# A gated four-branch encoder block on one core: reordered head pairs, a shorter reciprocal square root, and a last stage in groups of four tiles

## The diff under test

It has six parts.

- In a head pair ScalarE takes the tanh of a gate tile behind the next high part of the probabilities, where it took it before that part.
- The first pair's output (scaling, high part, low part, and the gate tile at its end) is moved from the end of that pair to behind the first and second maxima and exponents of the second pair. Two rotation steps of branch C are moved into branch B's first pair.
- Branch D transposes and splits each head's keys ahead of its queries, where the queries came first.
- `root` is one third-order step and one Newton step (nine small instructions in all) where it was three Newton steps (ten). EPS is added inside the first copy of the squares for the two norms behind a projection, where it was a step of its own.
- `spread` is a transpose of the broadcast factor where it was a matmul with the identity.
- In the last stage VectorE scales four tiles with one instruction, and GpSimd and VectorE add two tiles with one; of the last half GpSimd adds four tiles and VectorE four. Two tiles are stored with one DMA, those that VectorE adds from ScalarE's queue.

```diff
@@ -108,7 +108,7 @@
 for _b in BR:
-    TURN += dict(D=[("latent", c) for c in range(3)] + [(x, h) for h in range(4) for x in ("Dq", "Dk")],
+    TURN += dict(D=[("latent", c) for c in range(3)] + [(x, h) for h in range(4) for x in ("Dk", "Dq")],
                  B=["Bv0", "Bv1"], C=[("C", c) for c in range(3)]).get(_b, [])
...
@@ -120,7 +120,7 @@
-LAST_DVE = 5
+LAST_GROUP = 4
 KEPT0 = dict(post_mix=0, post_ffn=len(OUT_TILES))
...
@@ -135,7 +135,7 @@
     SPLIT += dict(D=[("latent", c) for c in range(3)] + [("V", "D", t) for t in range(NT)]
-                  + [(x, h) for h in range(4) for x in ("Dq", "Dk")],
+                  + [(x, h) for h in range(4) for x in ("Dk", "Dq")],
                   A=["Aq0", "Aq1", "Ak0", "Ak1"] + [("V", "A", t) for t in range(NT)],
...
@@ -514,16 +516,13 @@
-            for d in range(KD):
-                sp.wait_ge(x_pool, d + 1)
-                sp.dma_start(out[:, d, HALVES[0]], x[:, d, HALVES[0]]).then_inc(stored, 16)
-            for d in [*range(LAST_DVE - 1), *range(LAST_DVE, KD), LAST_DVE - 1]:
-                if d < LAST_DVE:
-                    sp.wait_ge(x_done, at(L - 1, 4 * KD, 2 * KD + d + 1))
-                else:
-                    sp.wait_ge(x_pool, KD + d - LAST_DVE + 1)
-                sp.dma_start(out[:, d, HALVES[1]], x[:, d, HALVES[1]]).then_inc(stored, 16)
-            sp.wait_ge(stored, 2 * 16 * KD)
+            for i, d in enumerate(range(0, KD, 2)):
+                sp.wait_ge(x_pool, i + 1)
+                sp.dma_start(out[:, d:d + 2, HALVES[0]], x[:, d:d + 2, HALVES[0]]).then_inc(stored, 16)
+            for i, d in enumerate(range(LAST_GROUP, KD, 2)):
+                sp.wait_ge(x_pool, KD // 2 + i + 1)
+                sp.dma_start(out[:, d:d + 2, HALVES[1]], x[:, d:d + 2, HALVES[1]]).then_inc(stored, 16)
+            sp.wait_ge(stored, 16 * KD)
...
@@ -571,10 +570,12 @@
                 if l == L - 1:
-                    for half, tiles in enumerate((range(KD), range(LAST_DVE, KD))):
-                        for i, d in enumerate(tiles):
-                            pool.wait_ge(scaled, at(l, 4 * KD, 2 * KD + KD * half + i + 1))
-                            pool.tensor_tensor(x[:, d, HALVES[half]], x[:, d, HALVES[half]], kept_h[:, d, HALVES[half]], ALU.add).then_inc(x_pool, 1)
+                    for half, tiles in enumerate((range(0, KD, 2), range(LAST_GROUP, KD, 2))):
+                        cols = HALVES[half]
+                        for d in tiles:
+                            group = d // LAST_GROUP if half == 0 else KD // LAST_GROUP
+                            pool.wait_ge(last_scaled, group + 1)
+                            pool.tensor_tensor(x[:, d:d + 2, cols], x[:, d:d + 2, cols], kept_h[:, d:d + 2, cols], ALU.add).then_inc(x_pool, 1)
...
@@ -649,6 +650,8 @@
                     pe.wait_ge(mix_factor, at(l, 1, 1))
+                elif n[0] == "spread" and (l, n[1]) == (L - 1, "post_ffn"):
+                    pe.wait_ge(last_scaled, (n[2] + 1) * KD // LAST_GROUP)
                 elif n[0] == "spread":
...
@@ -690,7 +693,7 @@
                 for tt in (2 * name[1], 2 * name[1] + 1) if name[1:] else range(NT):
-                    mm = pe.matmul(turn[t % 2][:, P * tt:P * tt + P], view(r_out[:, tt:], [[0, P]]), ident, start=True, stop=True)
+                    mm = pe.transpose(turn[t % 2][:, P * tt:P * tt + P], view(r_out[:, tt:], [[0, P]]), ident)
                 mm.then_inc(turn_done, 1)
             def gate_steps(l, b, point):
@@ -904,12 +907,12 @@
                 for h in range(4):
-                    for i, (name, tm, count) in enumerate((("Dq", dq_tm, 4), ("Dk", dk_tm, 3))):
+                    for i, (name, tm, count) in enumerate((("Dk", dk_tm, 3), ("Dq", dq_tm, 4))):
                         pe.wait_ge(latents, at(l, 4, count))
...
                 for j in range(2):
-                    wait_split(l, ("Dk", 2 * j + 1))
+                    wait_split(l, ("Dq", 2 * j + 1))
                     head_pair(l, "D", j)
...
@@ -1185,15 +1188,20 @@
-            def output_high(l, b, j):
+            def cross_odd(l, b, j):
...
+            def output_high(l, b, j):
...
                 hi(l, ("o", b, j), dst, src)
+                if (b, j) != ("B", 1):
+                    gate_tanh(l, b, gate_point(b, 2 * j, 12))
             def head_pair(l, b, j):
@@ -1201,6 +1209,8 @@
                     exponent(l, b, odd, t)
+                    if (j, t) == (1, 0):
+                        output_high(l, b, 0)
                     for n in gates_after(b, t):
...
@@ -1209,15 +1219,17 @@
                                        ACT.Copy).then_inc(share_wide, 1)
-                    gate_tanh(l, b, gate_point(b, even, 4 + i))
+                    if i:
+                        gate_tanh(l, b, gate_point(b, even, 3 + i))
                     if i == SHARE_AFTER + 1:
...
                         act.activation(share(j), turn[TURN_AT[("share", b, j)] % 2][:, :], ACT.Copy).then_inc(share_kept, 1)
-                output_high(l, b, j)
-                if (b, j) != ("B", 1):
-                    gate_tanh(l, b, gate_point(b, even, 12))
+                gate_tanh(l, b, gate_point(b, even, 11))
+                cross_odd(l, b, j)
+                if j:
+                    output_high(l, b, j)
...
@@ -1261,14 +1273,14 @@
                     value_parts(l, "D", t, view(kv[:, :, HD:P], [[2 * P, 2], [P, 2], [1, HD]]))
-                for n in range(6):
+                for n in range(5):
                     gate_tanh(l, "D", n)
                 for h in range(4):
+                    wait_turn_done(l, ("Dk", h))
+                    hi(l, ("Dk", h), kd_hi[0:DQK, h, :], turn[TURN_AT[("Dk", h)] % 2][0:DQK, :])
                     wait_turn_done(l, ("Dq", h))
                     hi(l, ("Dq", h), qd_hi[0:DQK, h, :], turn[TURN_AT[("Dq", h)] % 2][0:DQK, :], DQK ** -0.5)
-                    wait_turn_done(l, ("Dk", h))
-                    hi(l, ("Dk", h), kd_hi[0:DQK, h, :], turn[TURN_AT[("Dk", h)] % 2][0:DQK, :])
-                for n in range(6, 14):
+                for n in range(5, 14):
                     gate_tanh(l, "D", n)
...
@@ -1368,6 +1380,9 @@
                     keep(l, "post_ffn", KD)
+                    for i, d in enumerate(range(0, LAST_GROUP, 2)):
+                        act.wait_ge(last_added, i + 1)
+                        act.dma_start(out[:, d:d + 2, HALVES[1]], x[:, d:d + 2, HALVES[1]]).then_inc(stored, 16)
                     break
...
@@ -1423,18 +1438,22 @@
             def root(l, n, last=None, first=0, at_work=None):
-                v, y, t = (r[:, first:first + n] for r in (r_in, r_out, r_tmp))
+                v, y, t, p = (r[:, first:first + n] for r in (r_in, r_out, r_tmp, tiny[:, 76:100]))
                 if at_work is not None:
-                    v, t = at_work[:, first:first + n], at_work[:, 64 + first:64 + first + n]
+                    v, t, p = at_work[:, first:first + n], at_work[:, 64 + first:64 + first + n], t
                 step(l, dve.tensor_scalar(y.bitcast(I32), v.bitcast(I32), -0.5, float(0x5F3759DF), ALU.mult, ALU.add))
-                for i in range(3):
-                    step(l, dve.scalar_tensor_tensor(out=t, in0=v, scalar=-0.5, in1=y, op0=ALU.mult, op1=ALU.mult))
-                    step(l, dve.tensor_tensor(t, t, y, ALU.mult))
-                    e = dve.scalar_tensor_tensor(out=y, in0=t, scalar=1.5, in1=y, op0=ALU.add, op1=ALU.mult)
-                    if i == 2 and last is not None:
-                        e.then_inc(last, 1)
-                    else:
-                        step(l, e)
+                step(l, dve.tensor_tensor(t, v, y, ALU.mult))
+                step(l, dve.tensor_tensor(t, t, y, ALU.mult))
+                step(l, dve.tensor_scalar(p, t, 0.375, -1.25, ALU.mult, ALU.add))
+                step(l, dve.tensor_tensor(t, p, t, ALU.mult))
+                step(l, dve.scalar_tensor_tensor(out=y, in0=t, scalar=1.875, in1=y, op0=ALU.add, op1=ALU.mult))
+                step(l, dve.scalar_tensor_tensor(out=t, in0=v, scalar=-0.5, in1=y, op0=ALU.mult, op1=ALU.mult))
+                step(l, dve.tensor_tensor(t, t, y, ALU.mult))
+                e = dve.scalar_tensor_tensor(out=y, in0=t, scalar=1.5, in1=y, op0=ALU.add, op1=ALU.mult)
+                if last is not None:
+                    e.then_inc(last, 1)
+                else:
+                    step(l, e)
             def sum_square(l, name, m):
@@ -1442,7 +1461,7 @@
                 if m == 0:
-                    dve.tensor_copy(sc["sum"][:, :], sc["sq"][:, 0, :]).then_inc(summed, 1)
+                    dve.tensor_scalar(sc["sum"][:, :], sc["sq"][:, 0, :], EPS * DM / P, None, ALU.add).then_inc(summed, 1)
                 else:
...
@@ -1464,7 +1483,8 @@
                 v = turn[t % 2][:, a:a + n]
-                step(l, dve.tensor_scalar(v, v, EPS, None, ALU.add))
+                if name[0] in IN0:
+                    step(l, dve.tensor_scalar(v, v, EPS, None, ALU.add))
```

(48 more changed lines are left out.)

## The computation

```python
def rms_norm(x, g):
    return x * lax.rsqrt(jnp.mean(x * x, axis=-1, keepdims=True) + EPS) * g

def hybrid_mixer(xn, ...):
    proj = xn @ w_in                      # queries, keys, values, latents, gate logits
    o_a, o_b, o_c = ...                   # 4 heads of 64 each; softmax(q k^T * scale + bias) v
    qd = (rms_norm(dcq, d_qn) @ d_wq)     # 4 heads of 96, the last 32 rotated
    kvd = (rms_norm(dckv, d_kvn) @ d_wkv) # 4 heads of 64 key features (32 rotated ones added), 64 values
    o_d = dense_block_attention(qd, kd, kvd[..., D_NOPE:], 96 ** -0.5)
    y = jnp.einsum('bsnc,ncd->bsnd', branches, w_branch)
    merged = jnp.sum(sigmoid(gate_logits) * y, axis=2)
    return merged @ w_out

for l in range(2):
    x = x + rms_norm(hybrid_mixer(rms_norm(x, ln_pre_mix[l]), ...), ln_post_mix[l])
    gu = rms_norm(x, ln_pre_ffn[l]) @ ffn_w_gu[l]
    x = x + rms_norm((silu(gu[..., :D_FF]) * gu[..., D_FF:]) @ ffn_w_down[l], ln_post_ffn[l])
```

## The kernel as it stood

| | us |
|---|---|
| median of 3 runs | 1724.72 (1723.7 to 1724.93) |
| the profiled execution's own time | 1726.28 |
| its span | 1724.4 |
| TensorE (PE) busy | 1678.4 (97%) |
| GpSimd busy | 1096.2 (64%) |
| VectorE (DVE) busy | 829.4 (48%) |
| ScalarE (ACT) busy | 464.6 (27%) |
| last sum-of-squares matmuls (L672) begin, take | 1711.40, 0.61 |
| first of VectorE's eleven small steps behind them begins | 1712.05 |
| the eleventh begins, takes | 1714.04, 0.16 |
| last add of VectorE (L1529) begins, takes | 1720.65, 0.42 |

### One profiled run, no edit

How to read it: one execution, slowest core, us unless ns; L and a number is a source line. 1 busy time by engine, 2 the same in 40 slices (tenths; PEclk the granted TensorE clock), 3 DMA queues, 4 the chain that set the end, 5 groups by cost and what they waited for, 6 DMA issues and landing times. The chain is left out here.

```text
span 1724.4 us, 22190 instructions
## 1 busy us (share of the span) xinstructions
PE 1678.4 (97%) x8614; PEld 1403.5 (81%) x8614; DVE 829.4 (48%) x1527; ACT 464.6 (27%) x1063; POOL 1096.2 (64%) x1216
## 2 busy tenths in 40 slices
PE   7999999999999999999999999999999999999997
PEld 6778787777898888888977787977778988888886
DVE  6654558654566444300266535576554564443002
ACT  3441422434251111100244415134342411111000
POOL 8635557454679777677675365564536797766774
PEclk9999999999999999999999999999999999999998
DMA  5213222221213222222332131221122222222222
GB/s 213 74 49 110 65 95 74 74 73 50 98 52 120 98 98 98 82 94 92 115 116 74 49 121 51 98 74 53 70 74 74 99 98 98 98 98 75 101 93 74
DMA packets 27464, 151.42 MB, mean 88 GB/s; under 512 B 3611, under 2 KB 6939, under 8 KB 13504
## 3 DMA queue, kind: packets, MB, share of 16 engines
q1 hardware_dynamic: 23600, 141.22, 22.8%
q10 hardware_dynamic: 3760, 8.78, 1.6%
HBM read 147.88 MB, written 4.70 MB: 88 GB/s over the span
## 5 line engine op out<-in xcount | busy, mean ns | idle before, releaser
L540 POOL TENSOR_SCALAR w_hi<-raw 128x512 fp32r<-128x512 f32 (+3 forms) x576 | 365.8, 644 | 601.4 <-DMA raw<-stream 601.2
L544 POOL TENSOR_TENSOR w_lo<-raw,w_hi 128x512 fp32r<-128x512 f32 (+3 forms) x576 | 711.4, 1245 | 0.0
L590 PE MATMUL work<-h_hi,w_hi 128*128 128x512 f32 (+1 forms) x576 | 218.5, 379 | 1.3 <-DVE h_lo L1403 1.0
L591 PE MATMUL work<-h_lo,w_hi 128*128 128x512 f32 (+1 forms) x576 | 217.3, 377 | 0.0
L592 PE MATMUL work<-h_hi,w_lo 128*128 128x512 f32 (+1 forms) x576 | 217.3, 377 | 0.0
L709 PE MATMUL main<-h_hi,w_hi 128*128 128x512 f32 x512 | 208.7, 408 | 0.0
L709 PE MATMUL main<-h_lo,w_hi 128*128 128x512 f32 x512 | 207.2, 405 | 0.0
L709 PE MATMUL main<-h_hi,w_lo 128*128 128x512 f32 x512 | 205.8, 402 | 0.0
L590 PE MATMUL work<-act_hi,w_hi 128*128 128x512 f32 (+1 forms) x396 | 145.0, 366 | 0.0
L591 PE MATMUL work<-act_lo,w_hi 128*128 128x512 f32 (+1 forms) x396 | 144.7, 365 | 0.0
L592 PE MATMUL work<-act_hi,w_lo 128*128 128x512 f32 (+1 forms) x396 | 144.7, 365 | 0.0
(11 more groups left out here) (282 smaller groups left out, 3193.9 us busy)
## 6 DMA issues: line engine op xcount, KB each, us to landing
raw<-stream SPq DMA_DIRECT2D x106, 1024.0 KB, 4.8
raw<-stream SPq DMA_DIRECT2D x32, 704.0 KB, 3.9
raw<-stream SPq DMA_DIRECT2D x4, 832.0 KB, 4.5
x<-x_in ACTq DMA_DIRECT2D x4, 512.0 KB, 11.7
t_line<-t_first ACTq DMA_DIRECT2D x2, 1024.0 KB
rpb<-rpb_line ACTq DMA_DIRECT2D x32, 64.0 KB, 2.9
out<-x SPq DMA_DIRECT2D x16, 128.0 KB, 1.7
bias_b<-t_line ACTq DMA_DIRECT2D x2, 768.0 KB, 4.4
```

Of the source, the lines that this page charges most:

```text
L540: pool.tensor_scalar(w_hi[:, slot, parts[q]], raw[:, slot, parts[q]], 1.0, 0.0, ALU.mult, ALU.add).then_inc(piece_hi, 1)
L544: e = pool.tensor_tensor(w_lo[:, slot, part], raw[:, slot, part], w_hi[:, slot, part].bitcast(F32), ALU.subtract)
L590: pe.matmul(dst, a_hi, b_hi, start=first, stop=False, **kw)
L591: pe.matmul(dst, a_hi, b_lo, start=False, stop=False, **kw)
```

## A guess before measuring

TensorE was taken as the bound, busy 1678.4 of 1724.4 us. Spread 3.5, end 2.2, head pairs 3.0 and keys with root 0.3 sum to 9.0, from 1724.7 to 1715.7, shaded to 1716.3; range 1710.5 to 1720.5.

## On the chip

The kernel now needs 1.3% less time.

The changed kernel took 1701.12 us (median of 4 runs, 1700.64 to 1702.5) where the kernel before took 1724.21: a ratio of 0.9869, 95% interval 0.9856 to 0.9881. That is 23 us faster, outside the forecast's range of 1710.5 to 1720.5 and well over twice the forecast gain.

What follows compares the result with a forecast made beforehand.

Steps and rivals of the forecast that it cites:

- the term for the head pairs: Attention head pairs: tanh behind the high part and moved output take some 40 per cent of TensorE's waits; 3 us net.
- What the moved work would give back: Head pairs: scaling and rotations now among the maxima give back something of the gain, leaving 3 us net.
- the way to 1728 us: Gate tile and output among second pair's maxima delay scores, over 1 us in eight pair changes; about 1728; slower 0.03.
- Keys ahead of queries: Branch D's keys first, counted together with the shorter root elsewhere: 0.3 us gained.
- The spread as a transpose: Spread: 32 one-record transposes take about 5 us against 9.7 for 64 matmul records; 4.7 us removed, 3.5 outside the end.
- The end: Behind the last matmul: shorter root 0.4, spread 0.5, scaling and adds 1.3, together 2.2 us; DMA tail of 3.3 unchanged.

## Review

### Why the prediction was wrong: the waits in the attention branches were mis-sized

**The main cause of the outcome.** The kernel became 23 us faster because TensorE no longer waits inside the attention branches for ScalarE and VectorE, which had the same work to do but did something less urgent first. With the tanh, the first pair's output, branch C's rotation and the order of queries and keys all put back, the kernel took 1719.56 us where the changed one took 1700.86: some 18 of the 23 us (18.7 between these medians, which are from two rounds of runs, 18.3 between the traces, matmul by matmul). Half of it is the tanh: with it alone put back, the kernel took 1710.34 us. A tanh of 0.64 us stood ahead of the high part of the next probabilities, and ScalarE had stood idle for it, for 1.22 us in the dearest place, until VectorE had scaled its gate tile. Behind that high part stand VectorE's low part and TensorE's value matmul.

**The step that failed** is the term for the head pairs: "should take some 40 per cent", less what the moved work gives back, 3 us net. The mechanism was the right one, the size was wrong by a factor of about five: put back one by one, the tanh, the output and the rotation cost 9.5, 3.9 and 2.5 us, 16 in all (9.7, 3.9 and 3.2 by the traces). Three things were behind it.

- The term was built on two rows of TensorE's waits (6.0 us for low parts, 5.7 for maxima). The same view held 1.4 and 1.2 us more for low parts at other matmuls and 1.7 for exponents: 16.0 us in all. These rows were smaller, but the same cause stood behind them.
- The share of 40 per cent came from nothing in the profile. Had I walked one wait back in the timeline, it could have been read: TensorE stood 1.18 us by the listing, and ahead of the high part lay the tanh of 0.64 us, and ahead of the tanh 1.22 us in which ScalarE was idle until VectorE had scaled the gate tile. That is 1.86 us on the way of the high part, more than the whole wait, and in the changed kernel nothing of this wait was left. In all, ScalarE waited 59.0 us for scaled gate tiles of branches A, B and C before and 31.4 after, and 57.6 with the tanh alone put back. Of the 16.0 us listed 2.3 remain, so 86 per cent went and not 40.
- A listed wait is shorter than what it costs. The wait of 1.18 us, when it went, brought the matmul forward by 1.34, one of 0.83 us by 0.90. A 512-column matmul's record is 0.39 us long while such matmuls follow one another every 0.23 us, so the listing starts its count when TensorE could long have begun the next one. The Trainium skill says in "Perfetto Trace Analysis", section "Tensor Engine Instruction (MATMUL, LD_WEIGHTS)", that the end of a TensorE instruction is estimated by the profiler and not observed; the overlapping records here agree.

**What the moved work would give back** was feared as a cost and as the way to 1728 us: the traces show hardly anything of it. The output now stands behind the second pair's first maxima, and TensorE's waits for maxima still went from 5.7 us to 0.7. The most that can be seen is that with the rotation alone put back one value matmul of branch B gained 0.24 us in each layer, and as it gained the same with the order of queries and keys alone put back, even that is not clearly a cost of the moved work.

**Keys ahead of queries** was put, with the shorter root, at 0.3 us. The order put back alone cost 1.9 us by the medians (up to 0.9 of it may be the difference between two rounds of runs) and 1.5 by the traces. The profile had listed 0.6 us for the low part of the queries and another 1.7 as "issue", for a transpose that found no reason to wait in the listing; that row went with the order and came back with it, and I had not counted it.

**The spread as a transpose** was put at 3.5 us outside the end. The reading of the rows was right: the matmul was two records, the transpose is one, and TensorE's time for it fell from 9.7 to 5.8 us, 3.9 where 4.7 was forecast, as a record of the transpose took 0.18 us and not 0.16. With the four other parts put back, what is left of the change was worth 4.9 us, of which the end takes 1.8, so some 3.1 us fall to the spread and the root together, where 3.5 and a part of the 0.3 were forecast. They were not separated by a run.

**The end** was put at 2.2 us and measured 1.8 in the traces. From the sum-of-squares matmuls to the first scaling it went from 4.25 to 3.31 us, as forecast (0.9). The adds are what fell short: GpSimd's four tiles ended 4.24 us behind the start of the scaling, 4.1 by forecast, but VectorE's ended later, at 4.78, since its two adds of two tiles took 2.40 us, 0.60 a tile, where a single tile took 0.42 at the end of the kernel before; that they would run beside GpSimd's was not in the sum. The DMA behind the last add took 3.1 us, 3.3 before.

**The range** went down to 1710.5, which already needed the head pairs to give nearly three times their term. The listed waits, 16 us, could be read before and should have set the lower bound: with them in place of the 3 us the same sum gives 1702.7 us, and 1700.7 with the 2.3 us listed at branch D's transposes in place of the 0.3. The kernel measured 1701.12.

### What to carry to other kernels

When the busiest engine waits for a short chain over other engines, look at what each of them did just ahead of its link: work that nobody waits for yet (here a tanh of 0.64 us, an output, a rotation) should stand behind the link, even where these engines are busy for only half or a quarter of the time. It costs more than its own length where it waits for something itself: the tanh of 0.64 us had up to 2.4 us of idle time ahead of it, and everything behind it waited too. Price such a reordering by walking single waits back through the timeline and by adding all rows that share the cause, and take the sum of these listed waits as what it may give (here 16 us listed, and some 16 gained), not a fraction of it. Count the change from one matmul's start to the next, as the listed idle time understates it.

### What the runs showed of the hardware

VectorE's adds slowed beside GpSimd's. In the last stage of the changed kernel the two adds of 128x512 took:

```profile
L1551 DVE TENSOR_TENSOR x<-x,kept_h x2: 731/1239/1747, 1693.4 to 1694.0; 128x512 f32<-128x512 f32 x2
```

0.73 us the one, 1.75 the other, while GpSimd was adding until 1695.22. In the kernel before, the add of 128x256 that ran beside GpSimd took 0.74 us and the last four, three of them behind GpSimd's end, 0.42 to 0.50. GpSimd's add beside the long one was slow too, 1.72 us where its others of this shape took 1.25 to 1.29. All seven traces with this end have the two times of VectorE and GpSimd's 1.72 within 0.02 us, so it is no chance. The Trainium skill says in "SBUF — State Buffer", section "Who interferes with whom", that a VectorE instruction with two inputs in SBUF contends with a GpSimd instruction that reads SBUF, and that the order of issue decides which of them blocks. The two long adds, 1.75 and 1.72 us side by side, fit a contention; the short one of 0.73, which had GpSimd's first or second add beside it all its time, shows no sign of it. No run tried the end without this overlap, so the cause is not shown.

The two profiled executions differ by 25.6 us and the medians by 23. Part of that is TensorE's clock. In the kernel before it was granted 0.79 of full speed on average over these 8 us (second row), behind a stretch in which TensorE had stood still for 1 of 4 us:

```profile
1138.00:1142.00 4.00, 3.03 (x16) 1.84 (x14) 4.00 (x8) 0.06 (x1) 3.02 (x3) 1.00 0.59 215
1142.00:1150.00 8.00, 7.36 (x34) 5.03 (x34) 4.89 (x20) 4.67 (x17) 6.70 (x8) 0.79 0.06 25
```

The same place with the four parts put back:

```profile
1139.00:1147.00 8.00, 7.25 (x39) 5.24 (x40) 6.35 (x25) 6.32 (x21) 6.24 (x8) 1.00 0.11 47
```

(TensorE's busy us, its weight loads, VectorE, ScalarE, GpSimd, granted clock, DMA share, GB/s.) In the kernel before that is 3.4 us at the lower level of 1.2 GHz and, if all its work went at half speed, a cost of 1.7 us; matched matmul by matmul, the kernel with the four parts put back gains 1.5 us on it over these matmuls. That kernel had nearly the same wait at this place (1.38 us against 1.68, measured by what each lost there to the changed kernel) and kept its clock at 1.00, so the wait alone does not decide it, and a single profile is not enough to count this as part of the gain.
